# The forget-gate term of the Fox scores: from TensorE's matmuls to VectorE's row maximum

## The edit

Each head's gate row is stored to HBM (`c_row`), read back into partitions 0, 32, 64 and 96 of `gate_stage` (four heads at a time, the second four once GpSimd has spread the first four), and spread by GpSimd over 128 partitions into one of two buffers. VectorE's row maximum becomes a `tensor_tensor_reduce` that adds this buffer to the scores, negates, writes them back to PSUM and takes the minimum; ScalarE's exponential reads them with scale -1. The matmuls on `cK`, `sel` and `cK` themselves go. The load of `x_own` moves behind four loads of weights.

```diff
@@ -149,6 +149,7 @@
 EXT_AFTER = {FIRST["ga0"] + 2: (0, 1), FIRST["ga0"] + 3: (2,), FIRST["ga1"] + 1: (3,), FIRST["ga1"] + 2: (4,),
              FIRST["gb0"]: (5, 6), FIRST["gb0"] + 2: (7, 8, 9), FIRST["gb1"] + 3: (10,)}
 EXT_EARLY = sum(len(v) for v in EXT_AFTER.values())
+X_OWN_AT = EXT_FROM + RAW_EXT
 RAW_BEFORE = [next((m for m in range(n - 1, -1, -1) if RAW_AT[m] == RAW_AT[n]), None) for n in range(N_SLOTS)]
 RAW_TIMES = [sum(RAW_AT[m] == RAW_AT[n] for m in range(n + 1)) for n in range(N_SLOTS)]
 
...
@@ -372,6 +375,8 @@
         u_row = nc.dram_tensor("u_row", (ML_HEADS, SEQ), F32, kind="Internal").ap()
         em_row = nc.dram_tensor("em_row", (ML_HEADS, P), F32, kind="Internal").ap()
         M_row = nc.dram_tensor("M_row", (ML_HEADS, P), F32, kind="Internal").ap()
+        c_row = nc.dram_tensor("c_row", (FOX_HEADS, SEQ), F32, kind="Internal").ap()
+        key_bias = (bias0, bias1)
 
         def banks(a, n):
 
...
@@ -673,8 +679,6 @@
 
                 if j == 0:
                     pe.wait_ge(qT_set, 2)
-                    pe.wait_ge(sel_set, 5)
-                    pe.wait_ge(cK_lo, 2)
                     pe.wait_ge(kT_lo_set, 3)
                 else:
                     pe.wait_ge(kT_lo_set, j + 1)
@@ -685,14 +689,11 @@
                     for q_t, k_t in ((qT_hi, kT_lo), (qT_lo, kT_hi), (qT_hi, kT_hi)):
                         for odd in range(2):
                             dims = slice(odd * FOX_DIM, (odd + 1) * FOX_DIM)
-                            pe.matmul(PS[:, 2 + 2 * odd + i, :], q_t[dims, j, :], k_t[dims, j, keys],
-                                      start=q_t is qT_hi and k_t is kT_lo, stop=False)
-                    for odd in range(2):
-                        dims = slice(odd * FOX_DIM, (odd + 1) * FOX_DIM)
-                        last = pe.matmul(PS[:, 2 + 2 * odd + i, :], sel[dims, 2 * j + odd, :], cK[dims, keys],
-                                         start=False, stop=True)
-                        if i == 1:
-                            last.then_inc(score_mm, 1)
+                            ends = q_t is qT_hi and k_t is kT_hi
+                            last = pe.matmul(PS[:, 2 + 2 * odd + i, :], q_t[dims, j, :], k_t[dims, j, keys],
+                                             start=q_t is qT_hi and k_t is kT_lo, stop=ends)
+                            if i == 1 and ends:
+                                last.then_inc(score_mm, 1)
 
             def turn_p(h):
 
@@ -1070,6 +1071,7 @@
             act.wait_ge(gate_v, 7)
             act.activation(em[ml_rows, :], em[ml_rows, :], ACT.Exp, scale=-1.0).then_inc(gate_a, 1)
             act.dma_start(M_row, rows_z[ml_rows, OWN * P:SEQ]).then_inc(M_stored, 16)
+            act.dma_start(c_row, rows_u[ROW_FA:ROW_FA + FOX_HEADS, :]).then_inc(c_stored, 16)
             act.dma_start(u_row, rows_u[ml_rows, :]).then_inc(gates_stored, 16)
             split_hi(9)
             act.wait_ge(gate_a, 5)
@@ -1121,15 +1123,16 @@
             act.wait_ge(qb_step, 1 + 4 * TAPS)
             act.activation(qbT[:].rearrange("p h t -> p (h t)"), qb_acc[:].rearrange("p h t -> p (h t)"), ACT.Tanh,
                            scale=0.5).then_inc(qb_tanh, 1)
-            act.wait_ge(cK_zero, 1)
-            fox_rows = slice(ROW_FA, ROW_FA + FOX_HEADS)
-            for odd in range(2):
-                first = odd * FOX_DIM
-                act.activation(cK[first:first + FOX_HEADS, :], rows_u[fox_rows, :], ACT.Copy).then_inc(cK_hi, 1)
             for n in range(FIRST["ob"], FIRST["ob"] + 3):
                 split_hi(n)
 
-            act.wait_ge(cK_lo, 2)
+            def stage_gates(first):
+
+                for i in range(4):
+                    act.dma_start(gate_stage[32 * i:32 * i + 1, :], c_row[first + i:first + i + 1, :]).then_inc(stage_in, 16)
+
+            act.wait_ge(c_stored, 16)
+            stage_gates(0)
             for t in range(TT):
                 act.wait_ge(pass_mm, 24 + t + 1)
                 act.activation(vb[:, t, :, 0:ML_DIM], PS[:, t, :].rearrange("p (h d) -> p h d", h=ML_HEADS),
@@ -1169,12 +1172,15 @@
                 act.wait_ge(nmax_set, h + 1)
                 if h >= 2:
                     act.wait_ge(probT_mm, h - 1)
-                act.activation(prob[:, h % 2, :], banks(2 + 2 * (h % 2), 2), ACT.Exp, bias=nmax[:, h:h + 1],
+                act.activation(prob[:, h % 2, :], banks(2 + 2 * (h % 2), 2), ACT.Exp, bias=nmax[:, h:h + 1], scale=-1.0,
                                accum_out=p_sum[:, h:h + 1]).then_inc(prob_set, 1)
 
             for j in range(FOX_PAIRS):
                 softmax(2 * j)
                 softmax(2 * j + 1)
+                if j == 0:
+                    act.wait_ge(bias_set, 4)
+                    stage_gates(4)
                 if j in (0, 2):
                     fill_gate(j // 2)
                 act.wait_ge(probT_mm, 2 * j + 2)
@@ -1458,11 +1464,6 @@
             for t in range(TT):
                 dve.wait_ge(k_sq, t + 1)
                 dve.tensor_reduce(k_stat[:, 0, t, :], k_sq_t[:, t % 2], AX_X, ALU.add).then_inc(k_sum, 1)
-            for odd in range(2):
-                first = odd * FOX_DIM
-                dve.wait_ge(cK_hi, odd + 1)
-                dve.tensor_tensor(cK[first + 32:first + 32 + FOX_HEADS, :], rows_u[ROW_FA:ROW_FA + FOX_HEADS, :],
-                                  cK[0:FOX_HEADS, :].bitcast(F32), ALU.subtract).then_inc(cK_lo, 1)
             dve.wait_ge(k_root, 1)
             dve.reciprocal(k_stat[:, 2], k_stat[:, 1]).then_inc(k_inv, 1)
             dve.wait_ge(k_inv, 1)
@@ -1515,9 +1516,11 @@
 
             def row_max(h):
 
+                negated = banks(2 + 2 * (h % 2), 2)
                 dve.wait_ge(masked, h + 1)
-                dve.tensor_reduce(nmax[:, h:h + 1], banks(2 + 2 * (h % 2), 2), AX_X, ALU.max,
-                                  negate=True).then_inc(nmax_set, 1)
+                dve.wait_ge(bias_set, h + 1)
+                dve.tensor_tensor_reduce(out=negated, in0=negated, in1=key_bias[h % 2][:], scale=-1.0, scalar=-MASKED * 1e8,
+                                         op0=ALU.add, op1=ALU.min, accum_out=nmax[:, h:h + 1]).then_inc(nmax_set, 1)
 
             for j in range(FOX_PAIRS):
                 mask_own(2 * j)
@@ -1767,14 +1770,6 @@
             pool.memset(kb[:, :, 0:PAST], 0.0).then_inc(edges_set, 1)
             lo(*unit("ka"))
 
-            for i in range(4):
-                part = ident[:, 32 * i:32 * i + FOX_HEADS]
-                if i == 0:
-                    pool.tensor_copy(sel8[:], part).then_inc(sel_set, 1)
-                else:
-                    pool.wait_ge(sel_set, i)
-                    pool.tensor_tensor(sel8[:], sel8[:], part, ALU.add).then_inc(sel_set, 1)
-
             lo(*unit("qa0", 0, 2))
 
             pool.wait_ge(conv_done, ML_HEADS)
@@ -1789,20 +1784,26 @@
                     pool.wait_ge(k_sum, t - 1)
                 pool.tensor_tensor(k_sq_t[:, t % 2].rearrange("p (j o) d -> p j (o d)", o=2), ka[:, :, t, :],
                                    ka[:, :, t, :], ALU.mult).then_inc(k_sq, 1)
-            pool.wait_ge(k_sum, TT)
-            pool.memset(cK[:].bitcast(F32), 0.0).then_inc(cK_zero, 1)
             pool.wait_ge(k_inv, 1)
             for t in range(1, TT, 2):
                 keys = ka[:, :, t, :].rearrange("p j (o d) -> p j o d", o=2)
                 pool.tensor_tensor(keys, keys,
                                    k_stat[:, 2, t, :].rearrange("p (j o) -> p j o", o=2).unsqueeze(3).to_broadcast(
                                        [P, FOX_PAIRS, 2, FOX_DIM]), ALU.mult).then_inc(k_scaled_p, 1)
-            pool.wait_ge(cK_lo, 2)
             pool.wait_ge(gates_stored, 32)
+            pool.wait_ge(c_stored, 16)
             pool.memset(vb[:, :, :, ML_DIM:ML_DIM + 1], 1.0).then_inc(edges_set, 1)
-            pool.wait_ge(sel_set, 4)
             pool.wait_ge(pass_mm, 8 * len(PASSES))
-            pool.tensor_copy(sel[:], sel8[:].unsqueeze(2).to_broadcast([P, FOX_HEADS, P])).then_inc(sel_set, 1)
+            for h in range(FOX_HEADS):
+                if h:
+                    pool.wait_ge(bias_set, h)
+                else:
+                    pool.wait_ge(k_scaled_p, TT // 2)
+                    pool.wait_ge(edges_set, 2)
+                if h >= 2:
+                    pool.wait_ge(nmax_set, h - 1)
+                pool.wait_ge(stage_in, 16 * 4 * (h // 4 + 1))
+                pool.partition_broadcast(key_bias[h % 2][:], gate_stage[32 * (h % 4):32 * (h % 4) + 1, :]).then_inc(bias_set, 1)
             pool.wait_ge(inv_rows_set, 1)
             pool.dma_start(inv_row, inv_rows[:]).then_inc(inv_stored, 16)
             pool.wait_ge(inv_stored, 16)
@@ -1873,9 +1874,10 @@
                 for i in EXT_AFTER.get(n, ()):
                     load(EXT_FROM + i)
 
-            sp.wait_ge(score_mm, FOX_HEADS)
-            sp.dma_start(x_own[:], tiles[OWN]).then_inc(x_own_in, 16)
             for n in range(EXT_FROM + EXT_EARLY, N_SLOTS):
+                if n == X_OWN_AT:
```

(13 more changed lines are left out.)

## The computation

```python
def fox_attention(q, k, v, logf):
    c = jnp.cumsum(logf, axis=1).transpose(0, 2, 1)        # one row of 1,024 per head
    ...
        s = jnp.einsum('bqhd,bkhd->bhqk', qi, k).astype(jnp.float32) * scale
        s = s + ci[..., :, None] - c[:, :, None, :]
        s = jnp.where(k_pos[None, :] <= q_pos[:, None], s, -jnp.inf)
        p = jax.nn.softmax(s, axis=-1).astype(v.dtype)
        return jnp.einsum('bhqk,bkhd->bqhd', p, v)
...
x = x + hybrid_mixer(...)   # Fox attention (8 heads of 64) and mLSTM (4 heads of 128), gated and merged
x = x + swiglu_ffn(...)     # 1024 -> 2816 -> 1024
```

## Where the time went without the edit

| | |
|---|---|
| median of 3 runs | 396.14 us |
| the profiled execution's own time | 396.3 us |
| its span on the slowest core (core 3) | 394.5 us (the others 391.7 to 393.1) |
| mean granted TensorE clock | 0.996 on core 3, 1.000 on the others |
| busy: TensorE, VectorE, ScalarE, GpSimd | 387.9, 260.4, 215.5, 56.8 us |
| the chain that ended last | TensorE 93%, ScalarE 3%, VectorE 2%, DMA 1%, issue 1% |
| HBM | 77.14 MB read, 197 GB/s over the span |

### One profiled run, no edit

The page is one execution under the profiler, slowest core; times in us unless marked ns, Lnnn a source line. Parts: engine busy times, 40 slices in busy tenths (PEclk is TensorE's granted clock), DMA queues, the critical chain, the costliest instruction groups (busy, mean ns, idle before and its releaser), DMA issues.

```text
span 394.5 us, 5135 instructions; the slowest of 8 cores (391.7 to 394.5 us)
## 1 busy us (share of the span) xinstructions
PE 387.9 (98%) x2028; PEld 316.8 (80%) x2028; DVE 260.4 (66%) x304; ACT 215.5 (55%) x265; POOL 56.8 (14%) x53
## 2 busy tenths in 40 slices
PE   6999999999999999999999999999999999999997
PEld 5888868888888888888887788897567888888896
DVE  3560031555999222649359977878677999999982
ACT  4657451811223351332478666447739998787850
POOL 1141450020603202566010000100000000000000
PEclk8999999999999999999999999999999999999999
DMA  7999622315111105820425769898498999999931
GB/s 191 320 333 331 201 69 61 158 59 106 54 53 47 61 15 169 236 90 0 159 108 163 265 214 293 269 363 261 132 327 292 326 334 345 331 321 324 335 146 55
DMA packets 29144, 78.09 MB, mean 198 GB/s; under 512 B 8720, under 2 KB 9976, under 8 KB 29120
## 3 DMA queue, kind: packets, MB, share of 16 engines
q1 hardware_dynamic: 22984, 76.31, 58.1%
q10 hardware_dynamic: 5736, 0.90, 1.9%
q0 software_dynamic: 400, 0.55, 0.5%
HBM read 77.14 MB, written 0.55 MB: 197 GB/s over the span
## 4 chain that ended last, share of the span: by engine, by line
PE 93%; ACT 3%; DVE 2%; DMA 1%; issue 1%; SPq 0%; ACTq 0%; DVEq 0%
PE PS L493 7%; PE PS L494 7%; PE PS L492 7%; PE PS L928 5%; PE PS L926 5%; PE PS L927 5%; PE PS L505 4%; PE PS L507 4%; PE PS L506 4%; PE PS L560 4%; PE PS L561 4%; PE PS L568 4%; PE PS L794 3%; PE PS L783 3%; PE PS L785 3%; PE PS L784 3%
## 5 line engine op out<-in xcount | busy, mean ns | idle before, releaser
L1003 ACT ACTIVATE W_hi<-W_raw 128x1024 fp32r<-128x1024 f32 x113 | 116.0, 1056 | 61.8 <-PE PS L494 17.4
L473 DVE TENSOR_TENSOR W_lo<-W_raw,W_hi 128x1024 fp32r<-128x1024 f32 x104 | 123.2, 1226 | 35.7 <-ACT W_hi L1003 35.5
L492 PE MATMUL PS<-W_hi,actT_hi 128*128 128x512 f32 x128 | 49.9, 390 | 0.0
L494 PE MATMUL PS<-W_hi,actT_lo 128*128 128x512 f32 x128 | 49.8, 389 | 0.0
L493 PE MATMUL PS<-W_lo,actT_hi 128*128 128x512 f32 x128 | 49.8, 389 | 0.0
L473 POOL TENSOR_TENSOR W_lo<-W_raw,W_hi 128x1024 fp32r<-128x1024 f32 x9 | 23.5, 2615 | 100.3 <-ACT W_hi L1003 100.3
L926 PE MATMUL PS<-W_hi,h_hi 128*128 128x512 f32 (+1 forms) x96 | 36.6, 382 | 0.0
L928 PE MATMUL PS<-W_hi,h_lo 128*128 128x512 f32 (+1 forms) x96 | 35.7, 372 | 0.0
L927 PE MATMUL PS<-W_lo,h_hi 128*128 128x512 f32 (+1 forms) x96 | 35.7, 371 | 0.0
L492 PEld LDWEIGHTS PS<-W_hi,actT_hi 128*128 128x128 f32 x128 | 24.0, 188 | 5.0
L494 PEld LDWEIGHTS PS<-W_hi,actT_lo 128*128 128x128 f32 x128 | 24.0, 188 | 5.0
(11 more groups left out here) (238 smaller groups left out, 682.4 us busy)
## 6 DMA issues: line engine op xcount, KB each, us to landing
W_raw<-w_slots SPq DMA_DIRECT2D x125, 512.0 KB, 8.8
xT<-x_by_dim SPq DMA_DIRECT2D x6, 512.0 KB, 12.7
X_first<-x SPq DMA_DIRECT2D x5, 512.0 KB, 19.0
X_more<-x SPq DMA_DIRECT2D x3, 512.0 KB, 19.3
xT<-x_by_dim SPq DMA_DIRECT2D x3, 256.0 KB, 6.2
W_raw<-w_slots SPq DMA_DIRECT2D x2, 256.0 KB, 4.9
rstd_bc<-rstd_row ACTq DMA_DIRECT2D x1, 512.0 KB, 3.8
x_own<-x SPq DMA_DIRECT2D x1, 512.0 KB, 9.7
```

What stands on the lines that cost most here:

```text
L473: return engine.tensor_tensor(lo, raw(n), hi.bitcast(F32), ALU.subtract)
L492: pe.matmul(PS[:, t, :], actT_hi[:, k, tok], hi[:, cols], start=k == 0, stop=False)
L494: last = pe.matmul(PS[:, t, :], actT_lo[:, k, tok], hi[:, cols], start=False, stop=k == KT - 1)
L1003: act.activation(parts(n)[0], raw(n), ACT.Copy).then_inc(hi_set, 1)
```

## Expected

TensorE was taken to set the pace around the Fox pairs, except between pairs 0 and 1, where mask, maximum and exponential do. Sum: 396.1 - 0.9 (matmuls) + 0.1 (new pass) = 395.3 us, range 394.2 to 397.9.

## Timing with the edit

Slower: a run takes 0.52% more time than it did.

The changed kernel takes 398.63 us (median of 9 runs), the kernel before 396.24 us in the same comparison; the ratio is 1.0052, 95% interval 1.0029 to 1.0074. One of the nine executions of each kernel was slow (447.04 and 422.94 us) and is left out of the ratio. So the change is slower by half a per cent, 2.1 us, where 0.8 us less was forecast, and the time lies above the range. The profiled execution took 398.97 us, its span is 397.1 us on core 1, the others 393.4 to 396.0.

What follows compares the result with a forecast made beforehand.

Steps and rivals of the forecast that it cites:

- the removed matmuls: 16 TensorE matmuls on `cK`, 1.9 us: pairs 2 and 3 give back 0.47 us each, pairs 0 and 1 nothing.
- the new VectorE pass: VectorE's row maximum reading PSUM and SBUF, writing PSUM: 0.02 to 0.1 us for four critical passes, about 0.1 in all.
- the wait that was put at nothing: ScalarE's wait in pair 0: at 1.2 us per spread, terms arrive by 212.7, when ScalarE is just through with exponentials.
- the DMA issues behind it: Four reads issued from ScalarE's queue after its wait in pair 0; the prediction gave them no term and no size.
- The way to slower: 2.7 us spreads or GpSimd start-up delay ScalarE's copies to 217.4, pair 1's scores 2.5 us: 397.9 us; slower overall 0.23.

## Afterwards

### Why the prediction was wrong

It said: the removed matmuls hold TensorE for 1.9 us, of which 0.9 us are on the path; the new VectorE pass takes back 0.1; what ScalarE newly waits for costs nothing; 395.3 us. Two steps failed: the wait that was put at nothing, and the DMA issues behind it, which had no price at all. The time is 398.63 us (396.24 before), 0.5% slower (ratio 1.0052, 1.0029 to 1.0074).

The main cause of the measured outcome is ScalarE's wait for GpSimd's fourth spread and the four DMA issues behind it, put ahead of the gate copy that empties TensorE's next PSUM bank. With both moved off ScalarE, and all else of the change kept, the kernel took 396.15 us, 2.5 us less by the medians and 2.2 us by the ratios to the kernel before. The Fox stretch (from the first score matmul to the first numerator matmul of the mLSTM heads) fell from 46.4 to 44.0 us in the mean of the eight cores. The profile shows how: on the slowest core ScalarE was free at 212.3, the spread came at 213.44, the issues took 1.49 us, and TensorE stood still for 2.29 us. About 0.6 us of such a hole is absorbed: on the cores that kept their clock, a hole of about 1.95 us made the Fox stretch 1.3 us longer. Behind the hole, five of the eight cores worked at the 1.2 GHz level for some 3 us, which costs about 1.5 us more: from the end of the hole to the next product with the values it took 4.71 us on a core with the half clock and 3.18 us on one without (215.75 to 220.46 and 215.87 to 219.05). That a hole of TensorE alone takes the clock is shown, with a longer one, in the kernel before: with ScalarE held by eight spare DMA issues its hole is 3.4 us, all eight cores show the half clock, and it takes 401.57 us. With the wait alone on ScalarE (396.62 us, hole 0.76 us) or issues alone that hold it as long (396.96 us, hole 0.93 us) the Fox stretch grew by 0.2 and 0.3 us and the clock stayed; the loss of both is more than the sum because the slack of about 0.6 us is there only once and because the clock falls behind the long hole. The Trainium skill, TensorE: Matmul & The Clock Gate, section "What's actually happening", says that the array's clock has two states, half and full rate, and that how busy TensorE has been recently sets which. The granted clocks of 0.50 and 1.00 and their fall behind the holes agree with it.

Point by point:

- **"At 1.2 us the terms of heads 2 and 3 are there by 212.7, when ScalarE, which now waits for them, is just through with the exponentials": this step failed.** A spread took 1.30 us alone, and the fourth 2.01 us, as VectorE's W_lo subtraction was running when it started; both came by 213.44, 1.1 us after ScalarE was through. The slower fourth spread is 0.7 us of that. The Trainium skill, SBUF — State Buffer, section "Who interferes with whom", says that a VectorE instruction with two SBUF inputs contends with a GpSimd instruction that reads SBUF. The trace agrees: the subtractions of two SBUF tiles beside a spread took 1.35 and 2.18 us instead of 1.22, and the new pass, whose one input is in PSUM, stayed at 1.22 to 1.27 us.
- **The four DMA issues on ScalarE's queue were not priced at all: this step failed too.** They took ScalarE 1.13 to 1.50 us, as much as the wait (1.1 us) or more.
- **The way to slower (late spreads hold ScalarE, its copies end late, "the scores of pair 1 start 2.5 us late", 397.9 us) had the kind of loss right, but its cause and its first victim wrong.** It needed spreads of 2.7 us each or a start-up of the instruction; two of 1.30 and 2.01 us were enough, with the issues behind them. The first to wait was TensorE's own-token slot, released by the gate copy, 0.6 us of ScalarE's work before the probT copy. The clock was not in it.
- **Of the removed matmuls, pairs 2 and 3 were to give back 0.47 us each and pairs 0 and 1 nothing: right in kind, 0.94 us against 0.75 measured.** With only these matmuls left out of the kernel before, the Fox stretch fell from 44.15 to 43.4 us; the step from pair 0 to pair 1 was as long as before (8.96 against 9.01 us), those to pairs 2 and 3 were 0.44 and 0.40 us shorter, and 0.1 us was lost again behind them.
- **The new pass was put at "about 0.1 in all": 0.45 us.** This term of the sum was sized too small. With the new pass and only two spreads the Fox stretch was 43.8 to 43.9 us on seven of eight cores, against 43.4 with the old maximum. The pass is 0.03 us longer, and the maximum is there only after a read of the accumulator of 0.14 us. From the mask to the end of the second exponential that makes 4.02 us instead of 3.90, in each of the four pairs, and the transposes follow about 0.1 us later each time.
- With all spreads and a free ScalarE 44.0 us (mean of eight cores) are left of 44.15: the change without its hold is worth 0.15 us there, and in the time nothing that can be measured (ratio 0.9996, 0.9975 to 1.0017).

What stays open: why holes of 1.94 us were followed by a half clock on cores 2 and 6, and holes of 1.94 and even 2.25 us on cores 4 and 7 were not; and what the remaining 0.1 us of the new pass's 0.45 are.

### What to carry to other kernels

When work moves to an idle engine, look at who must hand it over: a wait and a few DMA issues in the queue of a third engine are priced like work, at the place where they stand, and the first instruction behind them decides who stops. On an engine pair that alternates within a microsecond, ask of every removed operation whether the other engine was already the later one; here two of four pairs gave nothing. A hole of TensorE of about 2 us can cost as much again in clock (here 1.3 us of the Fox stretch for the hole and 1.5 us for the clock), so two small delays must be added up before either is called harmless.

### What the runs showed of the hardware

- DMA issues from ScalarE back to back: four 4 KB reads from DRAM into one partition each in 1.13 to 1.50 us, six 4 KB copies from DRAM to DRAM in 3.72 us (0.62 us each), and ScalarE's next instruction waits for them. Two such copies went out while an exponential ran.
- GpSimd spreads one row of 1,024 f32 from partition 0, 32, 64 or 96 over 128 partitions in 1.30 us, and in 2.01 us when a VectorE subtraction of two SBUF tiles runs at its start; that subtraction takes 1.35 us instead of 1.22, and up to 2.18 when the spread was first.
- VectorE's add, scale and minimum in one pass over 128x1024 (PSUM and SBUF in, PSUM out) takes 1.24 us, and 0.14 us for the accumulator.
- GpSimd took 2.16 us to issue the four 4 KB reads.
